# An S5 mixer's T blocks: causal masking moved to GpSimd, output accumulation started by a zero matmul

**Profile.** How to read it: one execution, slowest core, us unless ns; L and a number is a source line. 1 busy time by engine, 2 the same in 40 slices (tenths; PEclk the granted TensorE clock), 3 DMA queues, 4 the chain that set the end, 5 groups by cost and what they waited for, 6 DMA issues and landing times.

```text
span 814.7 us, 10809 instructions
## 1 busy us (share of the span) xinstructions
PE 747.9 (92%) x4117; PEld 409.7 (50%) x4117; DVE 366.6 (45%) x668; ACT 242.1 (30%) x480; POOL 178.5 (22%) x203
## 2 busy tenths in 40 slices
PE   2988699899999998999999888999999999999997
PEld 2857536634343443345878776465344343333365
DVE  6998533532322232126676877044232222312264
ACT  5546115301101101015665636043010111100163
POOL 5991102120110111000446550031111010100000
PEclk8999889899999999999999999999999999999999
DMA  7062343999999999998489565571999999999661
GB/s 208 24 143 105 148 168 144 422 359 414 422 420 421 421 423 420 418 416 315 172 223 286 184 235 205 206 310 62 371 423 423 419 422 420 423 421 414 277 221 52
DMA packets 66516, 243.96 MB, mean 299 GB/s; under 512 B 21504, under 2 KB 22544, under 8 KB 44704
## 3 DMA queue, kind: packets, MB, share of 16 engines
q1 hardware_dynamic: 62208, 239.71, 74.9%
q0 software_dynamic: 1472, 3.24, 1.7%
q10 hardware_dynamic: 2784, 0.30, 0.3%
HBM read 240.55 MB, written 1.64 MB: 297 GB/s over the span
## 4 chain that ended last, share of the span: by engine, by line
PE 64%; DVE 14%; DMA 7%; SPq 5%; POOL 5%; ACT 3%; issue 2%; ACTq 0%; DVEq 0%; POOLq 0%
PE PS L1850 23%; PE PS L1880 11%; PE PS L1588 9%; DMA ring<-in_moe_w_up 7%; PE PS L1890 5%; PE PS L2081 3%; PE PS L1778 3%; DVE ringr L1071 3%; SPq L472 3%; PE PS L1819 2%; POOL s5V L673 2%; PE PS L1974 2%; SPq L473 1%; SPq L490 1%; POOL s5W L673 1%
## 5 line engine op out<-in xcount | busy, mean ns | idle before, releaser
L1850 PE MATMUL PS<-ring,xe 128*64 128x512 f32 x1024 | 231.2, 604 | 11.8 <-DMA ring<-in_moe_w_up 9.5
L1850 PEld LDWEIGHTS PS<-ring,xe 128*64 128x64 f32 x1024 | 78.6, 139 | 159.5 <-issue 159.5
L1880 PE MATMUL PS<-ring,actT 128*64 128x512 f32 x512 | 116.9, 598 | 1.7 <-DVE actT L1352 1.4
L652 POOL COPY xe<-xg 128x512 f32 x60 | 47.0, 783 | 297.4 <-PE PS L1850 287.7
L1366 DVE TENSOR_TENSOR olo<-PS,ohi 128x512 fp32r<-128x512 f32 x64 | 44.2, 691 | 123.7 <-ACT ohi L919 123.7
L1352 DVE COPY actT<-PS 128x256 f32<-128x256 f32 x32 | 13.6, 424 | 170.7 <-PE PS L1861 170.7
L919 ACT ACTIVATE ohi<-PS 128x512 fp32r<-128x512 f32 x64 | 38.2, 598 | 152.9 <-PE PS L1880 152.9
L911 ACT ACTIVATE act<-PS 128x256 f32<-128x256 f32 x32 | 12.3, 385 | 221.4 <-PE PS L1850 221.4
L1071 DVE SCALAR_TENSOR_TENSOR ringr<-ring,gT,dwh 128x512 fp32r<-128x512 f32 x80 | 63.1, 844 | 23.0 <-ACT dwh L778 21.7
L1880 PEld LDWEIGHTS PS<-ring,actT 128*64 128x64 f32 x512 | 34.6, 136 | 67.0 <-issue 67.0
L1588 PE MATMUL PS<-ringr,rawh 128*128 128x512 f32 x160 | 63.3, 396 | 2.9 <-DVE ringr L1071 2.9
(11 more groups left out here) (318 smaller groups left out, 952.0 us busy)
## 6 DMA issues: line engine op xcount, KB each, us to landing
ring<-in_moe_w_down SPq DMA_DIRECT2D x64, 1024.0 KB, 19.7
ring<-in_moe_w_gate SPq DMA_DIRECT2D x52, 1024.0 KB
ring<-in_moe_w_up SPq DMA_DIRECT2D x52, 1024.0 KB
ring<-in_moe_w_gate SPq DMA_DIRECT2D x24, 512.0 KB
ring<-in_moe_w_up SPq DMA_DIRECT2D x24, 512.0 KB
ring<-in_nat_w_qkv SPq DMA_DIRECT2D x6, 2048.0 KB
ring<-in_ple_w_gate SPq DMA_DIRECT2D x4, 2048.0 KB
ring<-in_s_w_out SPq DMA_DIRECT2D x2, 2048.0 KB
```

The lines of the kernel that those rows point to most:

```text
L652: pool.tensor_copy(xe[:, e % 4, :, :], xg[:, :, bass.ds(first, CAP)]).then_inc(S("xe_ready"), 1)
L1850: ins = mm(PS[CAP * h_:CAP * h_ + CAP, 0, :].rearrange("p (u f) -> p u f", u=2), xe[:, (2 * p + h_) % 4, k, :], wv[h_][:, k], start=k == 0 ...
L1880: ins = mm(PS[CAP * h_:CAP * h_ + CAP, 2 + n, :], actT[:, k, CAP * h_:CAP * h_ + CAP], wd[h_][:, k, 512 * n:512 * n + 512], start=k == 0, ...
```

**Old kernel.**

| what | value |
|---|---|
| median of 3 runs | 810.3 us |
| the profiled execution's own time | 816.55 us |
| its span | 814.7 us |
| PE busy | 747.9 us (92%) |
| DVE busy | 366.6 us (45%) |
| POOL busy | 178.5 us (22%) |
| chain that ended last | PE 64%, DVE 14%, DMA 7%, SPq 5%, POOL 5% |
| DVE products L1129 and L1130, at 16.87 and 17.21 us | 0.43 us each |
| PE between 69 and 81 us | 11.75 us busy of 12.00, clock 1.00 |
| PE clock, 84 to 93.2 us and 100 to 106 us | 0.81 and 0.50 |

**Reference program.**

```python
u = (h @ w_in).astype(f32)
ug = u.reshape(bsz, seq, S5_GROUPS, S5_GROUP)
y = d_skip * u
for direction, reverse in ((0, False), (1, True)):
    lam_bar = jnp.exp(lam * dt)
    b_bar = ((lam_bar - 1.0) / lam)[..., None] * b
    bu = jnp.einsum('gph,blgh->blgp', b_bar, ug)
    _, states = lax.associative_scan(_ssm_combine, (a, bu), axis=1, reverse=reverse)
    y = y + jnp.einsum('ghp,blgp->blgh', c, states).real.reshape(bsz, seq, S5_WIDTH)
```

**Modification.**

`low_l` goes. ScalarE now copies direction 1 of T whole (128x512) out of PSUM and counts `T1_raw`; GpSimd masks it in place with one `affine_select` for each of the eight blocks. GpSimd no longer waits for `angle_steps` 4 before it computes the chunk phases. The product pair for s5V's powers moves from before b_bar to before the fifth pair (n == 4), and PSUM bank 1 is used for the transposes of c in turn. VectorE computes mr and mi whole before its first `mask_T`, and its masks come later. TensorE runs all eight `T_products`, then a matmul of a zero row against ones into each of banks 6 and 7 (it starts the accumulation), then all of `direct`, then `from_states`.

```diff
-            link(pool.memset(low_l[:, :], 1.0))
-            link(pool.affine_select(out=low_l[:, :], ...))
+            link(pool.memset(zrow[:, :], 0.0))
@@ gpsimd: chunk phases
             norm_pow(0)
-            pool.wait_ge(S("angle_steps"), 4)
             link(pool.tensor_scalar(ct1, ct1, MAGIC, None, ALU.subtract))
@@ gpsimd: after the sums
+            for n in range(SG // 4):
+                pool.wait_ge(S("T1_raw"), n + 1)
+                tb = s5T[1][:, 4 * n:4 * n + 4, :]
+                pool.affine_select(out=tb, in_=tb, compare_op=ALU.is_ge, fill=0.0, base=0,
+                                   pattern=[[0, 4], [-SH, L], [0, SH]], channel_multiplier=1)\
+                    .then_inc(S("T1_ready"), 1)
@@ scalar: c, inputs, T1
-                              PS[:, 6 + c, :].rearrange("p (j b h) -> p j b h", j=4, h=SH), ACT.Copy)\
+                              PS[:, 1, :].rearrange("p (j b h) -> p j b h", j=4, h=SH), ACT.Copy)\
-            for n in range(10):
+            for n in range(8):
                 weights_T(n)
                 ac.wait_ge(S("T_done"), 2 * n + 2)
-                for l in range(L):
-                    ls = slice(SH * l, SH * l + SH)
-                    ins = ac.activation(s5T[1][:, 4 * n:4 * n + 4, ls],
-                                        PS[:, 2 * (n % 2) + 1, :].rearrange("p (g n) -> p g n", g=4)[:, :, ls],
-                                        ACT.Copy, scale=low_l[:, l:l + 1])
-                ins.then_inc(S("T1_ready"), 1)
+                ac.activation(s5T[1][:, 4 * n:4 * n + 4, :].rearrange("p g n -> p (g n)"),
+                              PS[:, 2 * (n % 2) + 1, :], ACT.Copy).then_inc(S("T1_raw"), 1)
@@ vector: powers and products
-            ve.wait_ge(S("powx_ready"), 4)
-            tt(pwP[:, 1, 0], pw[:, 4], pw[:, 6], ALU.mult)
-            link(tt(pwP[:, 1, 1], pw[:, 4], pw[:, 5], ALU.mult))
                 if n == 4:
+                    ve.wait_ge(S("powx_ready"), 4)
                     ve.wait_ge(S("cT_ready"), 2)
+                    tt(pwP[:, 1, 0], pw[:, 4], pw[:, 6], ALU.mult)
+                    link(tt(pwP[:, 1, 1], pw[:, 4], pw[:, 5], ALU.mult))
@@ vector: states and masks
             tt(mr, vr, C_, ALU.mult)
             link(tt(ta, vi, S_, ALU.mult))
+            tt(mi, vi, C_, ALU.mult)
+            link(tt(tb, vr, S_, ALU.mult))
+            tt(mr, mr, ta, ALU.add)
+            link(tt(mi, mi, tb, ALU.subtract))
             ve.wait_ge(S("sum_ready"), 8)
             mask_T(0)
-            tt(mi, vi, C_, ALU.mult)
             mask_T(1)
-            link(tt(tb, vr, S_, ALU.mult))
-            tt(mr, mr, ta, ALU.add)
-            mask_T(2)
-            link(tt(mi, mi, tb, ALU.subtract))
-            mask_T(3)
@@ in the scan loop, and after it
-                mask_T(4 + 2 * m)
+                mask_T(2 + 2 * m)
-                mask_T(5 + 2 * m)
+                mask_T(3 + 2 * m)
             tt(mr, qr, C_, ALU.mult).then_inc(S("S_ready"), 1)
+            mask_T(6)
             stt(ta, qi, -1.0, S_, ALU.mult, ALU.mult).then_inc(S("S_ready"), 1)
+            mask_T(7)
@@ tensor: transposes of c through bank 1
+                pe.wait_ge(S("cT_ready"), c + 1)
@@ tensor: T, direct, from_states
-            for n in range(SG // 4 + 3):
-                if n < SG // 4:
-                    T_products(n)
-                if n >= 3:
-                    direct(n - 3)
-            for w, n in enumerate((0, 4, 1, 5)):
-                from_states(w, n)
+            for n in range(SG // 4):
+                ...   # T_products(n), which waits for T0_ready and T1_raw n - 1
+            for k in range(2):
+                mm(PS[:, 6 + k, :].rearrange("p (b n) -> p b n", b=4), zrow[:, :],
+                   bc(ones[0:1, :].bitcast(F32), 1, 4), start=True, stop=False)
+            for b in range(8):
+                pe.wait_ge(S("T0_ready"), b + 1)
+                pe.wait_ge(S("T1_ready"), b + 1)
+                for d in range(2):
+                    outputs(b, lambda j, b_: us[:, 8 * j + b_, :], lambda g: s5T[d][:, g, :], False)
+            for w, n in enumerate((0, 4, 1, 5)):
+                ...   # from_states(w, n), as before
```

More of the change, by code:

```diff
@@ L117, in program @@
         dskip = new("dskip", [P, SW // P])
-        low_l = new("low_l", [P, L])
         assert addr[0] <= base + 4096, addr[0] - base
@@ L299, in program @@
         quarter = at("quarter", [P, 1], F32, O1 + 3936)
+        zrow = at("zrow", [1, P], F32, A_S + 5632)
         pw = at("pw", [P, 7, SG, L], F32, O1 + 4096)
@@ L591, in _ @@
                                     base=SH - 1, pattern=[[SH, L], [0, SH]], channel_multiplier=-1))
-            link(pool.memset(low_l[:, :], 1.0))
-            link(pool.affine_select(out=low_l[:, :], in_=low_l[:, :], compare_op=ALU.is_ge, fill=0.0, base=0,
-                                    pattern=[[-SH, L]], channel_multiplier=1))
             link(pool.iota(wp_i[0:64, :], pattern=[[-1, L]], base=L - 1, channel_multiplier=0))
@@ L845, in _ @@
             inputs(1)
-            for n in range(10, 16):
+            for n in range(8, 16):
                 weights_T(n)
@@ L1143, in _ @@
             link(tt(bt2, b_re, ci, ALU.mult))
-            ins = tt(bbar[:, 1], bbar[:, 1], bt2, ALU.add)
-            ins.then_inc(S("angle_steps"), 1)
-            ve.wait_ge(S("angle_steps"), 4)
+            link(tt(bbar[:, 1], bbar[:, 1], bt2, ALU.add))
             for n in range(8):
@@ L1646, in _ @@
                 for a in range(4):
-                    ins = pe.transpose(PS[:, 6 + c, P * a:P * a + P],
+                    ins = pe.transpose(PS[:, 1, P * a:P * a + P],
                                        craw[:, c, a].rearrange("p d n -> p (d n)"), ident[:, :])
                 ins.then_inc(S("c_T"), 1)
+                pe.wait_ge(S("cT_ready"), c + 1)
             def weights_T(n):
@@ L1691, in _ @@
             inputs(1)
-            for n in range(10, 12):
+            for n in range(8, 12):
                 weights_T(n)
@@ L1703, in _ @@
             pe.wait_ge(S("prod_ready"), 8)
-            def T_products(n):
+            for n in range(SG // 4):
                 pe.wait_ge(S("sum_ready"), 6 + 2 * (n // (SG // 8)))
@@ L1707, in T_products @@
                     pe.wait_ge(S("T0_ready"), n - 1)
-                    pe.wait_ge(S("T1_ready"), n - 1)
+                    pe.wait_ge(S("T1_raw"), n - 1)
                 for gg in range(4):
@@ L1717, in T_products, with outputs @@
                                 ins.then_inc(S("T_done"), 1)
-            def outputs(b, lhs, rhs, first, last):
+            pe.wait_ge(S("consts"), 1)
+            for k in range(2):
+                mm(PS[:, 6 + k, :].rearrange("p (b n) -> p b n", b=4), zrow[:, :], bc(ones[0:1, :].bitcast(F32), 1, 4),
+                   start=True, stop=False)
+            def outputs(b, lhs, rhs, last):
                 for j in range(4):
@@ L1724, in outputs @@
                     ins = mm(PS[NC_ * j:NC_ * j + NC_, 6 + b // 4, P * (b % 4):P * (b % 4) + P], lhs(j, b), rhs(g),
-                             start=first and b % 4 == 0, stop=last and b % 4 == 3)
+                             start=False, stop=last and b % 4 == 3)
                 if last and b % 4 == 3:
                     ins.then_inc(S("y_done"), 1)
-            def direct(b):
-                pe.wait_ge(S("T0_ready"), max(b + 1, 3))
+            for b in range(8):
+                pe.wait_ge(S("T0_ready"), b + 1)
                 pe.wait_ge(S("T1_ready"), b + 1)
                 for d in range(2):
-                    outputs(b, lambda j, b_: us[:, 8 * j + b_, :], lambda g: s5T[d][:, g, :], d == 0, False)
-            def from_states(w, n):
+                    outputs(b, lambda j, b_: us[:, 8 * j + b_, :], lambda g: s5T[d][:, g, :], False)
+            for w, n in enumerate((0, 4, 1, 5)):
                 pe.wait_ge(S("S_ready"), w + 1)
@@ L1740, in from_states @@
                     outputs(b, lambda j, b_: sc[n][:, 4 * b_ + j, :],
-                            lambda g: s5V[:, w // 2, g].rearrange("p l h -> p (l h)"), False, w == 3)
-            for n in range(SG // 4 + 3):
-                if n < SG // 4:
-                    T_products(n)
-                if n >= 3:
-                    direct(n - 3)
-            for w, n in enumerate((0, 4, 1, 5)):
-                from_states(w, n)
+                            lambda g: s5V[:, w // 2, g].rearrange("p l h -> p (l h)"), w == 3)
             pe.wait_ge(S("ys_part"), 2)
```

**Forecast.** GpSimd and VectorE, then VectorE alone, bound the end up to 84 us, TensorE from there. VectorE's gains, then TensorE's serial work, put the states' end at 95.3 against 93.05 us: +2.2, hence 812.5 us, range 808.5 to 817.5.

**Effect.** The kernel now needs 1.1% more time.

The changed kernel took 820.38 us (median of 5 runs, 817.7 to 821.62), the kernel before 810.3 us in runs beside it. The ratio is 1.0111, with a 95% interval of 1.0065 to 1.0157. The ratios in this document are not ratios of the medians shown beside them, and can differ from those by 0.0015: here the medians alone give 1.0124.

The account below looks back on a forecast made before the run.

Parts of the forecast that it names:

- The sign: Whole kernel: slower by 2.2 us, as the states' end moves from 93.05 to 95.3 us.
- the last sum ends, and VectorE's work on the states begins, 0.9 us earlier: End of GpSimd's sums and start of VectorE's state work: near 58.0 us instead of 58.9.
- The two products were to cost 0.9 us at the fifth pair: VectorE's moved products: 0.9 us saved before b_bar, 0.9 us paid again in a chain with no slack.
- GpSimd's phase work was to move out of the way: GpSimd before its first sum: chunk phases run earlier, no longer holding that sum about 0.8 us past its operands.
- the mask after the last scan ends 20.3 us behind the start of that work: VectorE behind the scans: mask ends near 83.0 - 0.9 - 2.4 - 1.4 = 78.3 us, work starting near 58.0.
- GpSimd's masks run alongside and are not last: GpSimd's masking of T: runs beside the other engines' work and does not set the end.
- TensorE gives the gain back: TensorE after the mask: T products 2.1 us, zero matmuls 1.9, direct blocks 4.1, states 8.9, ending at 95.3.
- everything behind the outputs shift by as much as they did: Rest of the kernel: shifts by 2.2 us, since the expert weights too are loaded after the outputs.
- the strongest way to be slower: TensorE at half clock in T products, zero matmuls and direct blocks: some 9 us more, 822 us; no chance of its own.

**Why the forecast was wrong.**

The forecast was 812.5 us, within 808.5 to 817.5, with 7 chances in 100 of more than 1% slower. The kernel took 820.38 us, 10.1 us more than before. The sign was right and the size far off.

**Main cause.** Two small products were moved in front of the fifth pair of products, where GpSimd is busy with a sum. The first of them multiplies two SBUF tensors. It took 4.74 us instead of 0.43, because it waited until the sum ended at 45.54 us, and it stood on the path that sets the end. Three things show it. With one of its inputs copied to PSUM ahead of time, and the rest of the change in place, it took 0.43 us, the outputs were ready 5.6 us earlier, and the kernel took 1.0059 times the kernel before (1.0037 to 1.0080) instead of 1.0111. With only this move made in the kernel before, the product took 4.75 us again and the kernel 1.0079 times as long (1.0045 to 1.0113). And the PSUM bank that it writes was the same in the slow and in the quick case. By the medians 5.2 of the 10.1 us hang on this one instruction; the share is not sharper than that, as the intervals of the two ratios overlap. With the two products put back ahead of b_bar, where they had cost 0.43 us each, only 3.5 us came back at the outputs (ratio 1.0089, 1.0058 to 1.0120): one of them now took 1.26 us beside GpSimd's phase work, and VectorE later waited 1.17 us for TensorE.

The page "SBUF — State Buffer" of the Trainium skill, section "Who interferes with whom", says that a VectorE instruction with two SBUF inputs contends with a GpSimd instruction that reads SBUF, and that the second to begin waits for the first. These traces agree for GpSimd's sums of two tensors (4.74 us beside one, instead of 0.43) and for its `affine_select` (a scan of 2.94 us beside one, instead of 2.28).

**Second cause.** TensorE's serial order, with zero matmuls and direct blocks behind all T products. With the product's input in PSUM and TensorE's old order together, the kernel took 1.0024 times the kernel before (1.0002 to 1.0047), and the outputs were ready 2.7 us earlier than with the PSUM input alone. From VectorE's last mask behind the scans to the outputs it took 11.55 us, and 14.8 with the new order. By the medians, the two undone together leave 2.7 us of the 10.1, and at the outputs 0.8 of 9.1. The share of the second rests on medians and traces: its interval and that of the PSUM input alone (1.0037 to 1.0080) overlap. Alone, TensorE's old order brought the outputs forward by 4.75 us, of which 2.0 came from ahead of the last T products, where no scan was held by a GpSimd mask, and the time of its runs does not show it (ratio 1.0120, 1.0078 to 1.0162).

Step by step:

- **Forecast: the last sum ends, and VectorE's work on the states begins, 0.9 us earlier.** Wrong, and the step that failed: that work began 5.4 us later (64.31 instead of 58.90), 6.3 us off the forecast of 58.0. Both terms of it fell. The two products were to cost 0.9 us at the fifth pair, and they cost 5.1. GpSimd's phase work was to move out of the way, so that the first sum would begin earlier. It ran beside b_bar instead: the last step of b_bar (two SBUF inputs) began at 20.16, while GpSimd subtracted two tensors from 19.85 to 22.20, and took 2.60 us instead of 0.69. So the first sum began at 27.34 instead of 27.05. The step took 2.6 us in every kernel with the earlier phase work but the one with the two products put back, where it came later and took 1.41; no run undid this part alone.
- **Forecast: the mask after the last scan ends 20.3 us behind the start of that work.** It took 23.2. GpSimd's masks lengthened a subtraction, three scans and a product by 2.5 us in all (with ScalarE masking again, 1.84 went back to 1.22, 2.93 to 2.27 and 1.72 to 1.22, and the stretch took 20.5 us, where 20.3 was forecast), and a mask waited 0.51 us for T products, in a stretch where the granted clock was 0.77. That GpSimd's masks run alongside and are not last was true of their ends, and it missed what they did to VectorE.
- **Forecast: TensorE gives the gain back, with zero matmuls of 1.9, direct blocks of 4.1 and states of 8.9 us.** The mechanism was right, and the sizes were 1.98, 3.5 and 7.2. The states were the cheaper: in the kernel before the granted clock over the same matmuls was 0.81, and here it was 1.00. From that mask to the end of the outputs it took 14.75 us, and 17.0 was forecast.
- **The sum.** 6.3 + 2.9 - 2.3 = 6.9 us is the miss at the outputs, 102.2 instead of 95.3. The medians missed by 7.9 us, 820.4 instead of 812.5. The forecast let everything behind the outputs shift by as much as they did (9.1 us, against 10.1 between the medians); that held to within 1 us, which the spread of the runs does not resolve.
- **Forecast: the strongest way to be slower is TensorE at half clock during T products, zero matmuls and direct blocks, some 9 us.** After TensorE had sat idle for 4.6 us, the clock did fall, to 0.77 for 7.4 us, and cost about 1 us (7.21 against 3 x 2.06); in the zero matmuls and direct blocks it was 1.00. It was not what made the kernel slower.

The warning was in the trace of the kernel before:

```profile
11.04 1.91 POOL L661 TENSOR_TENSOR sc<-t,cidx 128x1024 f32<-128x1024 f32 x1
...
11.88 1.12 DVE L1109 TENSOR_TENSOR pq<-pq 128x32 f32<-128x32 f32 x1 [1.45 <-ACT pq L806]
```

This product of 32 columns on VectorE took 1.12 us, where the like of it took 0.19, while GpSimd's product of two tensors ran from 11.04 to 12.95. The forecast priced the moved products by their length in the old place.

What stays open. Some 2.7 us of the 10.1 are not accounted for by runs: the interval of the kernel with both causes undone still lies just above 1. GpSimd's masks are a candidate, as they delayed the outputs by 2.3 us in the trace, but the kernel with ScalarE masking was no faster (1.0122, 1.0087 to 1.0156). A kernel with all three undone was not tried.

TensorE's granted clock is another. From the second copy-out to the end, the profiled executions took 715 to 722 us, in no order that follows the edits: the four whose mean clock was 0.967 to 0.969 took 719.1 to 721.8 us, the four at 0.972 to 0.981 took 715.2 to 719.2. The whole times go the same way. Of 33 executions of the kernel before, which had a mean clock of 0.977, the three at 0.966 to 0.971 took 813.6 to 814.8 us, and the median of the others was 809.4. The executions of the changed kernel had a mean clock of 0.9705, those with TensorE's old order alone 0.967, and those with both causes undone 0.976. So a part of the 10.1 us can lie in a lower clock behind the outputs, and the gain of the old order can have been lost there. No run separates the two, nor shows whether the change lowers the clock.

**What to carry to other kernels.**

An instruction's length belongs to its place: before one is moved, look at what the neighbour engine runs there. A small VectorE operation with two SBUF inputs beside a long GpSimd sum cost what was left of the sum, 4.74 us for 0.43; with one input in PSUM it cost its own length. And work that hid in gaps of TensorE has to be priced in full when it is put behind the last event of another engine: here the zero matmuls and direct blocks, 5.4 us from 89.6 to 95.0, stood between the last T products and the states.

**What the runs showed of the hardware.**

- The wait goes both ways, by who is first. A scan that began with a GpSimd mask took 2.94 us instead of 2.28; a mask that began 0.8 us into a scan took 2.13 us instead of 0.85 and ended 0.65 us behind the scan.
- Products with one input in PSUM were never held: VectorE's 2048-column products beside the sums took 2.3 us in every kernel.
- GpSimd's one-tensor `tensor_scalar` held VectorE only at its start. It ran from 16.98 to 19.76 us, and an addition of two SBUF tensors on VectorE at 18.11 (line 1138) took its usual 0.69 us. In the kernel with the pair put back, where it ran from 16.94 to 19.81, a product that began 0.15 us into it took 1.26 us instead of 0.43. The page "SBUF — State Buffer" of the Trainium skill, section "SBUF: two separate sides", says that whichever instruction starts first gets the ports that VectorE and GpSimd share for its whole length; for `tensor_scalar` on GpSimd these rows do not agree, and they decide here.
- A matmul of one zero row with 512 columns was no cheaper than one of full depth: 1.98 us for four records, 0.50 each, against 0.47 each for 44 records of the gated projection in the kernel before.
